# Layer norm, long convolution and gates of a hybrid decoder layer placed into other slots of one loop

**Profiler page.** One profiled execution on the slowest core, in us unless ns is written; L12 is line 12 of the kernel. 1 busy time (PEld: TensorE's weight loads), 2 busy tenths in 40 slices (PEclk: granted clock), 3 DMA queues, 4 the chain that ended last, 5 costly groups with the idle time before them and its releaser, 6 DMA issues.

```text
span 726.6 us, 11105 instructions; the slowest of 8 cores (711.9 to 726.6 us)
## 1 busy us (share of the span) xinstructions
PE 629.3 (87%) x3196; PEld 282.9 (39%) x3196; DVE 435.1 (60%) x640; ACT 391.5 (54%) x588; POOL 173.5 (24%) x222
## 2 busy tenths in 40 slices
PE   4488999999899999999887719778969999999892
PEld 2123444444344444444333204334434444444330
DVE  0457437676677767677788895522136567537365
ACT  4255347776566786676878857442124334434242
POOL 1225102313213231411421666643312000000000
PEclk9868999999999999999999859889998999999998
DMA  8974404517735344353620245485991351050203
GB/s 189 199 195 67 78 19 77 90 37 143 127 60 90 56 70 79 57 90 62 107 37 10 50 97 103 88 141 97 218 239 44 73 203 16 14 193 1 87 31 120
DMA packets 47738, 68.20 MB, mean 94 GB/s; under 512 B 10128, under 2 KB 23824, under 8 KB 47632
## 3 DMA queue, kind: packets, MB, share of 16 engines
q0 software_dynamic: 19616, 28.88, 26.1%
q1 hardware_dynamic: 28064, 38.61, 19.0%
HBM read 79.15 MB, written 10.83 MB: 124 GB/s over the span
## 4 chain that ended last, share of the span: by engine, by line
PE 55%; DMA 12%; DVE 10%; SPq 10%; issue 7%; ACT 5%; POOL 1%; DVEq 1%; ACTq 0%; POOLq 0%
PE psg L413 25%; SPq L1308 8%; PE psg L508 7%; PE psg L447 7%; DMA cvb<-w_pg 5%; DMA xf<-xT_p 4%; PE psg L498 4%; PE psg L496 3%; PE psg L437 3%; DMA T<-taps 2%; PE psg L512 2%; DVE xb L940 1%; DVE xb L935 1%; DVE hb L986 1%; PE psg L397 1%
## 5 line engine op out<-in xcount | busy, mean ns | idle before, releaser
L413 PE MATMUL psg<-uT,ring 128*128 128x512 bf16 x1024 | 241.1, 386 | 4.8 <-DVE uT L868 3.7
L413 PEld LDWEIGHTS psg<-uT,ring 128*128 128x128 bf16 x1024 | 100.2, 99 | 130.1 <-issue 18.4
L1172 POOL TENSOR_TENSOR asq<-aa 128x512 f32<-128x512 f32 x32 | 33.2, 1036 | 242.7 <-ACT aa L691 234.8
L474 PE MATMUL psg<-uT,ring 128*128 128x512 bf16 x256 | 64.5, 412 | 29.4 <-DVE cvb L957 29.4
L447 PE MATMUL psg<-vI,T 128*128 128x512 bf16 x288 | 66.8, 378 | 2.4 <-DMA T<-taps 2.4
L498 PE MATMUL psg<-mixB,cvb 128*128 128x512 bf16 x256 | 62.1, 386 | 0.0
L963 DVE TENSOR_TENSOR hb<-psg,hb 128x512 f32<-128x512 f32 x32 | 22.0, 689 | 53.6 <-PE psg L496 30.4
L474 PEld LDWEIGHTS psg<-uT,ring 128*128 128x128 bf16 x256 | 25.7, 104 | 63.7 <-issue 41.4
L663 ACT ACTIVATE bxt<-psg 128x512 bf16<-128x512 f32 x32 | 42.7, 1333 | 12.4 <-PE psg L413 12.4
L724 ACT ACTIVATE mixB<-hb 128x512 bf16<-128x512 f32 x24 | 15.1, 631 | 59.4 <-DVE hb L963 59.4
L1178 POOL TENSOR_TENSOR cv<-cv,accQ 128x512 f32<-128x512 f32 x32 | 41.1, 1312 | 22.8 <-DVE cv L950 20.0
(11 more groups left out here) (199 smaller groups left out, 1051.4 us busy)
## 6 DMA issues: line engine op xcount, KB each, us to landing
ring<-w_in POOLq DMA_DIRECT2D x40, 256.0 KB, 6.7
T<-taps POOLq DMA_DIRECT2D x32, 288.0 KB, 4.6
hb<-xT_p SPq DMA_DIRECT2D x32, 256.0 KB, 6.1
yT_p<-hb SPq DMA_DIRECT2D x32, 256.0 KB, 2.3
xf<-xT_p SPq DMA_DIRECT2D x6, 1024.0 KB, 28.8
vI<-vch SPq DMA_DIRECT2D x128, 32.0 KB, 1.9
cvb<-cvb SPq DMA_DIRECT2D x128, 32.0 KB, 3.0
cvb<-w_out POOLq DMA_DIRECT2D x12, 256.0 KB, 5.8
```

Of the source, the lines that this page charges most:

```text
L413: i = pe.matmul(ps[:], lhsT=w[:, kc * 128:(kc + 1) * 128], rhs=uT[:, kc, nt * TN:(nt + 1) * TN], start=(kc == 0), stop=(kc == 7))
L474: i = pe.matmul(ps[:], lhsT=slot_of(p)[:, kc * 128:(kc + 1) * 128], rhs=uT[:, kc, nt * TN:(nt + 1) * TN], start=(kc == 0), stop=(kc == 7))
L1172: pool.tensor_tensor(out=a2[u % 2][:], in0=aa[u % 2][:], in1=aa[u % 2][:], op=ALU.mult).then_inc(p_a2, 1)
```

**Timings so far.**

| what | value |
|---|---|
| time, median of 3 runs (lowest to highest) | 725.21 us (724.45 to 726.47) |
| span of the profiled execution, slowest core | 726.6 us (711.9 to 726.6 us over the cores) |
| busy over the span: TensorE, VectorE, ScalarE, GpSimd | 629.3, 435.1, 391.5, 173.5 us |
| TensorE busy, 0 to 50 us and 50 to 100 us | 28.39 and 44.66 us, granted clock 0.87 and 0.89 |
| DMA share, 0 to 50 us and 50 to 100 us | 0.94 and 0.36 |
| slot 0 of the loop starts; last projection of the loop ends (timeline) | near 92 us; 415 us |
| TensorE busy, 100 to 350 us | 50.00, 47.63, 50.00, 50.00, 50.00 us of 50 each, clock 1.00 |
| TensorE busy, 430 to 490 us | 17.45, 15.42, 14.56 us of 20 each, clock 0.79, 0.84, 0.84 |
| TensorE busy, 600 to 680 us | 38.30 and 40.00 us of 40 each |

**Computes.**

```python
u = _rmsnorm(h, g_norm)
z = u @ w_in                                   # 1024 -> 5120: a_val, a_glu, a_gate, b_x, b_gate
v = a_val * sigmoid(a_glu)
v, new_a = _causal_dwconv(v, buf_a, w_dw_a, b_dw_a)          # 31 taps: the long convolution
v = silu(_layernorm(v, ln_g, ln_b)) * silu(a_gate)           # norm over the 1024 channels
xb, new_b = _causal_dwconv(b_x, buf_b, w_conv_b, b_conv_b)   # 4 taps
r = sigmoid(xb @ w_r + b_r); i = sigmoid(xb @ w_i + b_i)     # 8 heads of 128
log_a = -8 * r * softplus(-lam); a = exp(log_a)
bx = sqrt(-expm1(2 * log_a)) * (i * xb)
h_t = a_t * h_(t-1) + bx_t                                   # scan over the tokens
yb = h_t * silu(b_gate)
h = h + concat([v, yb]) @ w_out
h = h + (p @ w_pe) * sigmoid(h @ w_pg)
y = _rmsnorm(h, g_final)
```

**Patch.**

- The remaining a units go into slots 1 to 17 and the long convolution into slots 1 to 20; its statistics are taken in slot 21.
- Center and rescale of the layer norm go into slots 22 to 29 (four units per slot), its SiLU into slots 23 to 30, and four a_gate projections with their products into each of the slots 24 to 31. The gate block after the loop is gone.
- From slot 23 on the root of 1 - a^2 is taken as exp(0.5 ln(.)) and one slot later; up to there it stays a square root, for two slots at once.
- The spread of v before the long convolution and the return after the layer norm are one DMA of 128 rows per group in place of four of 32 rows; for this the channels lie on the partitions as 4 * channel + phase, in taps, constants and the block matrix too.
- x and y are stored tile by tile in memory, and the first tile is loaded in four DMAs in place of eight.
- In the head one of eight squares goes to GpSimd, and the sums are carried further before TensorE, which takes 2 matmuls in place of 4 for tiles 1 to 3. The norm factors stay in their PSUM bank.
- w_out, w_pg and w_pe are loaded in slots 22 to 31. The copies of the old sample states go from the middle of the loop to the store of the results, and the sample's small work moves behind the loop.

```diff
 
 A_AT = [[] for _ in range(NU)]
 for _k in range(8, 32):
-    A_AT[1 + (_k - 8) * 23 // 24].append(divmod(_k, 4))
+    A_AT[1 + (_k - 8) * 17 // 24].append(divmod(_k, 4))
 A_FIRST = [(c, nt) for nt in range(NT) for c in range(2)]
 A_NO = {a: n for n, a in enumerate(A_FIRST + [a for l in A_AT for a in l])}
 CONV_AT = [[] for _ in range(NU)]
 for _i in range(NU):
-    CONV_AT[1 + 28 * _i // 32].append(_i)
+    CONV_AT[1 + 20 * _i // 32].append(_i)
+U_ST = 21
+U_CEN, U_LN, U_GT = 22, 23, 24
 
 
...
-        return slice(kc * SEQ + t * TN, kc * SEQ + (t + 1) * TN)
+    def xcols(kc, t, n=1):
+        return slice((8 * t + kc) * TN, (8 * t + kc + n) * TN)
 
...
                 else:
-                    for j in range(4):
-                        pe.wait_ge(*((p_xadd, 2 * t - 1 + j) if j < 2 else (v_xadd, 2 * t - 3 + j)))
-                        i = pe.matmul(ps[:], lhsT=ones32[:], rhs=xsq[t % 2][2 * j][:], start=(j == 0), stop=(j == 3))
+                    pe.wait_ge(p_xadd, 4 * t)
+                    for j in range(2):
+                        i = pe.matmul(ps[:], lhsT=ones32[:], rhs=xsq[t % 2][4 * j][:], start=(j == 0), stop=(j == 1))
                 i.then_inc(e_xs, 1)
 
             def xstat_s():
...
@@ -581,30 +583,32 @@
                 a_unit(1, t)
             bx(0)
             for u in range(NU):
-                late = not A_AT[u] and u > 0
+                late = U_ST <= u < U_GT
                 if u < NU - 1 and not late:
                     bx(u + 1)
                 conv_b(u)
                 if u < NU - 1 and late:
                     bx(u + 1)
-                if u == 29:
+                if u == U_ST:
                     channel_stats()
-                if u == NU - 1:
-                    gate(0)
-                    gate(1)
+                if u >= U_GT:
+                    gate(4 * (u - U_GT))
+                    gate(4 * (u - U_GT) + 1)
                 for c, nt in A_AT[u]:
                     a_unit(c, nt)
                 for i_ in CONV_AT[u]:
                     conv_a(i_)
                 gates(u)
                 inproj(32 + u // 4, u % 4, ("bg", u), e_bg)
-            for n in range(2, NU):
-                gate(n)
-            held.clear()
+                if u >= U_GT:
+                    gate(4 * (u - U_GT) + 2)
+                    gate(4 * (u - U_GT) + 3)
+                if u == U_CEN + 7:
+                    held.clear()
             for s in range(NT):
                 for m in range(8):
                     mixed(s, m)
-                    if (s, m) == (0, 6):
+                    if (s, m) == (1, 0):
                         sample_gates()
                     if (s, m) == (1, 6):
                         sample_stats()
...
                     act.wait_ge(e_xs, t - 1)
-                for kc in range(8):
+                for kc in range(8 if t == 0 else 7):
                     if t == 0:
-                        act.wait_ge(d_x0[kc], 16)
+                        if kc % 2 == 0:
+                            act.wait_ge(d_x0[kc // 2], 16)
                     elif kc % 4 == 0:
                         act.wait_ge(d_x[2 * t + kc // 4], 16)
                     act.activation(out=xsq[t % 2][kc][:], in_=xf[t][:, kc, :], func=AF.Square).then_inc(a_sqx, 1)
@@ -640,9 +645,7 @@
                 act.wait_ge(e_xs, t + 1)
                 act.activation(out=ps[:], in_=ps[:], func=AF.Ln, scale=1.0 / D, bias=EPS).then_inc(a_lnx, 1)
                 act.wait_ge(a_lnx, t + 1)
-                if t >= 2:
-                    act.wait_ge(v_uT, 8 * (t - 1))
-                act.activation(out=rbc[t % 2][:], in_=ps[:], func=AF.Exp, scale=-0.5).then_inc(a_rbx, 1)
+                act.activation(out=ps[:], in_=ps[:], func=AF.Exp, scale=-0.5).then_inc(a_rbx, 1)
 
             def root_xs():
...
@@ -685,6 +688,10 @@
                 act.wait_ge(e_i, u + 1)
                 ps_i = bank_of[("i", u)]
                 act.activation(out=ps_i[:], in_=ps_i[:], func=AF.Tanh, scale=0.5, bias=dcol(D_HBI, c)).then_inc(a_thi, 1)
+
+            def gate_exp(u):
+                c = u // 4
+                ps = bank_of[("r", u)]
                 act.wait_ge(a_thr, u + 1)
                 if u >= 2:
                     act.wait_ge(v_hb, u - 1)
@@ -699,6 +706,12 @@
             def gate_sqrt(u):
                 act.wait_ge(p_a2, u + 1)
                 act.activation(out=a2[u % 2][:], in_=a2[u % 2][:], func=AF.Sqrt, scale=-1.0, bias=1.0).then_inc(a_a2, 1)
+
+            def gate_root(u):
+                act.wait_ge(p_a2, u + 1)
+                act.activation(out=a2[u % 2][:], in_=a2[u % 2][:], func=AF.Ln, scale=-1.0, bias=1.0).then_inc(a_lnr, 1)
+                act.wait_ge(a_lnr, u - U_CEN + 1)
+                act.activation(out=a2[u % 2][:], in_=a2[u % 2][:], func=AF.Exp, scale=0.5).then_inc(a_a2, 1)
 
             def silu_gate(n):
                 c, nt = divmod(n, 4)
...
             act.wait_ge(v_dec, 3)
             bx_copy(0)
             for u in range(NU):
+                late = u >= U_LN
                 if u < NU - 1:
                     bx_copy(u + 1)
-                if u % 2 == 0 and u >= 2:
+                if 2 <= u <= U_CEN and u % 2 == 0:
                     gate_sqrt(u - 2)
                     gate_sqrt(u - 1)
-                if u == 29:
+                if u == U_ST:
                     act.wait_ge(e_st, 1)
                     act.activation(out=mean2[:], in_=bank_of[("mean",)][:], func=AF.Square).then_inc(a_msq, 1)
+                if U_LN <= u < U_LN + 8:
+                    silu_ln(4 * (u - U_LN))
+                    silu_ln(4 * (u - U_LN) + 1)
+                if u >= U_GT:
+                    silu_gate(4 * (u - U_GT))
+                    silu_gate(4 * (u - U_GT) + 1)
                 for c, nt in A_AT[u]:
                     tanh_glu(c, nt)
                 for i_ in CONV_AT[u]:
                     conv_out(i_)
-                gate_exp(u)
+                gate_tanh(u)
+                if not late:
+                    gate_exp(u)
+                if U_LN <= u < U_LN + 8:
+                    silu_ln(4 * (u - U_LN) + 2)
+                    silu_ln(4 * (u - U_LN) + 3)
                 tanh_bg(u)
-                if u == 29:
+                if u >= U_GT:
+                    silu_gate(4 * (u - U_GT) + 2)
+                    silu_gate(4 * (u - U_GT) + 3)
+                if late:
+                    gate_exp(u)
+                    gate_root(u - 1)
+                if u == U_ST:
                     act.wait_ge(v_var, 1)
                     act.activation(out=rstd[:], in_=rstd[:], func=AF.Ln, bias=EPS).then_inc(a_lnv, 1)
                     act.wait_ge(a_lnv, 1)
                     act.activation(out=rstd[:], in_=rstd[:], func=AF.Exp, scale=-0.5).then_inc(a_rstd, 1)
-                if u == 30:
-                    for n in range(4):
-                        silu_ln(n)
-            gate_sqrt(NU - 2)
-            gate_sqrt(NU - 1)
-            for n in range(4, 8):
-                silu_ln(n)
-            for n in range(NU):
-                silu_gate(n)
-                if n + 8 < NU:
-                    silu_ln(n + 8)
-                if n == 3:
-                    act.wait_ge(e_sz, 32)
-                    act.activation(out=bxs[:], in_=s8(psM[:, M_BX:M_BX + 128]), func=AF.Copy).then_inc(a_smp, 1)
-                    act.activation(out=gs[:], in_=s8(psM[:, M_BG:M_BG + 128]), func=AF.Silu).then_inc(a_smp, 1)
-                    act.activation(out=ths[:], in_=s8(psM[:, M_AG:M_AG + 128]), func=AF.Tanh, scale=0.5).then_inc(a_smp, 1)
+            gate_root(NU - 1)
             for s in range(NT):
                 for m in range(8):
                     half_h(s, m)
...
                 xb_bias(u)
-                if u == 30:
-                    for n in range(4, 8):
-                        center(n)
+                if U_CEN <= u < U_CEN + 8:
+                    center(4 * (u - U_CEN))
+                    center(4 * (u - U_CEN) + 1)
                 if u >= 2:
                     lru(u - 2)
-                if u == 29:
+                if u == U_ST:
                     dve.wait_ge(a_msq, 1)
                     dve.tensor_tensor(out=rstd[:], in0=bank_of[("e2",)][:], in1=mean2[:], op=ALU.subtract).then_inc(v_var, 1)
+                if u >= U_GT:
+                    gated(4 * (u - U_GT))
+                    gated(4 * (u - U_GT) + 1)
+                if U_CEN <= u < U_CEN + 8:
+                    center(4 * (u - U_CEN) + 2)
+                    center(4 * (u - U_CEN) + 3)
                 for c, nt in A_AT[u]:
                     glu(c, nt)
                 for i_ in CONV_AT[u]:
                     gather_stats(i_)
                 b_first(u)
                 bg_silu(u)
-                if u == 29:
-                    for n in range(4):
-                        center(n)
-            for n in range(8, 12):
-                center(n)
+                if u >= U_GT:
+                    gated(4 * (u - U_GT) + 2)
```

(174 more changed lines are left out.)

105 lines of the change are left out of this document (47 added, 58 removed).

**Outcome.** The edit hardly moved the run time (-0.43%).

The changed kernel took 723.76 us as median of 20 runs, the kernel before 726.56 us in the same comparison; the ratio is 0.9957 (95% interval 0.9939 to 0.9975), so the change wins about 3 us of 726.

What follows compares the result with a forecast made beforehand. TensorE was taken to bound the loop, and a layer norm, return and product chain the part after. Savings of 14 us (loop and gates), 6.0 (w_pg), about 7 (head) and about 1 (last norm) made 28 us: 697 us, range 685 to 717.

Steps and rivals of the forecast that it cites:

- the move into the slots: Loop and gate block: 412 us before, 398 us after, including some 10 us for late taps and seam; saves 14 us.
- What bounds the kernel: TensorE bounds the loop; after it TensorE waits for the chain of layer norm, return transfer and product.
- Slots 0 to 20: Loop slots with 1134 matmuls of 512 columns, eight per 1.72 us: 244 us, staying bound by TensorE.
- late taps and the seam: Loop and gate work: an allowance of some 10 us on top of the slots' sum of 388 us.
- Slots 21 to 23: Slots with little TensorE work, set by VectorE and GpSimd: about 8 us each, 24 us.
- Slots 24 to 31: Late slots with 11.6 us of matmuls, ScalarE busy 14 to 15 us; taken as 15 us each, 120 us.
- Banks handed on late: Slots 24 to 31: the allowance by which ScalarE's 14 to 15 us per slot was taken as 15 us.
- the sum itself: ScalarE per late slot: one copy, four SiLU, four of 0.58, gates and root, two or three table loads: 14 to 15 us.
- The other side: Slower case: convolutions wait for taps, late slots take 17 us through banks; 24 + 16 us more, 737 us; chance of slower 0.10.
- the 24 us for taps: Slower case, loop: closer convolutions wait for their taps in the twelve slots that hold two, 2 us each.
- Head: Start of the kernel: x in whole tiles and half the fp32 matmuls gain about 7 us.
- After the start of the mixed projection: Kernel's last part: the 6.0 us wait for w_pg goes by loading early, and the last norm gains about 1 us.

**Why the prediction missed.**

Forecast was 697 us, 28 us faster; measured was a ratio of 0.9957, 3 us faster. The direction was right, the size was not, and the sign comes from the head and from the part behind the mixed projection, 4.4 us each: the move into the slots, forecast at 14 us less, made loop and gates 6.4 us longer. The main cause is the slots 24 to 29: they took 18.1 us each in place of the 15 us that I had counted, because the mean of the layer norm holds one of seven PSUM banks there. With the mean copied to SBUF and that bank freed in slot 21 the same kernel took 703.77 us against 728.71 us of the kernel before, inside the range that was forecast (685 to 717 us). How the loss arises: between the first long convolution and the mixed projection TensorE idled 4 us less than before (40.1 against 44.2 us), but its 1851 matmuls took 367.3 us in place of 356.9. The low clock came back behind the short waits: the granted clock was 0.87 over the last 163 us of that stretch, where the kernel before had 0.82 over its last 89 us.

- **What bounds the kernel (right).** Loop on TensorE, gate block on a chain of other engines. But the chain of the gate block was taken as given, and its largest link was not looked up: VectorE's product waited 37.8 us for the return transfers, whose 16 issues per chunk cost 0.64 us each in the queue. With one transfer per row group and nothing else the kernel before took 715.20 us, 13.5 us less. That removed the three later waits of TensorE in the gate block, 11.9 us together; the first and longest, 17.5 us, stayed.
- **Slots 0 to 20 (held, but for slot 0).** Said: 244 us of matmuls and some 10 us for late taps and the seam. From the short convolution of slot 1 to that of slot 21 it took 342.59 - 90.59 = 252.0 us for 1112 matmuls, 239 us at 1.72 us for eight; the largest loss is one wait of 3.7 us for taps, behind which nine matmuls took 4.00 us instead of 2.11. Slot 0, up to the short convolution of slot 1, took 8.3 us, in the kernel before 6.7, as 16 matmuls in it took 5.07 us instead of 3.61. Loop and gate block before were put at 412 us from a start near 92 us; the short convolution of slot 0 started at 88.28 us, so it was 415 us.
- **Slots 21 to 23 (mis-sized).** Said: 24 us; took 372.90 - 342.59 = 30.3 us. The longest wait of TensorE there, 7.1 us, is for VectorE's bias and cast of slot 23, which stand in its order behind a step that waited 2.3 us for ScalarE's root, a scan and two centers, and beside GpSimd's rescale; the cast itself took 1.29 us instead of 0.43.
- **Slots 24 to 31 (the step that failed).** Said: 15 us each, from ScalarE's busy time, 120 us in all; took 505.82 - 372.90 = 132.9 us, 18.1 us in each of slots 24 to 29 and 24.2 us in the last two, where the bank is back in the round. "Banks handed on late" was allowed for by rounding up, not by counting: ten banks per slot in a round of six put the next projection on the bank of gate r, which ScalarE's Exp frees near the end of its slot: 2.8 us of idle per slot, and behind it eight matmuls in 2.67 to 3.57 us instead of 1.89. The granted clock from 373 to 482 us was 0.87, and 0.98 in the same slots with seven banks. ScalarE was busy 80 of 109 us: the sum itself, 13 us a slot, was about right, but it set nothing. The control settles it: with the mean copied to SBUF but the bank held the kernel took 726.89 us (ratio 0.9976), with the bank given back 703.77 us (ratio 0.9646), each ratio to the kernel before on its own chip. A second and smaller part is GpSimd's rescale, which slows VectorE beside it: with it cut to 8 of 512 columns and the bank still held these slots took 16.3 us and the kernel 714.06 us. That the slots of the seven-bank kernel come to 14.6 us, near the 15 of the sum, is in part luck: VectorE is busier there than ScalarE, 82 against 78 of 88 us.
- **The other side.** Its mechanism, late slots of 17 us because three engines wait for each other through the banks, is what happened; the 24 us for taps that were to come with it did not, so the time stayed just under that of before and not at 737 us. I had the right rival and gave it too small a chance.
- **Head (mis-sized).** Said: 7 us; took 4.4 us. The six loads of x land after 21.8 us in place of 28.8, but TensorE then waits 9.8 us for GpSimd's sums of squares where it waited 11.8 us for VectorE's, and 3.8 us for weights where it waited 1.1 us. On the kernel with row-group transfers, the head with tile order and norm factors in PSUM brought 715.20 - 709.27 = 5.9 us.
- **After the start of the mixed projection (mis-sized).** Said: 6.0 + 1 us; took 4.4 us. The wait of 6.0 us for w_pg is gone. One wait of 1.1 us for ScalarE's bf16 copy is new, and TensorE's busy time there is 0.6 us longer; the waits for that copy (2.0 us) and for a sum of squares (2.8 us) were there before. What the last norm gave was not measured by itself.

Balance of the two profiled executions: -4.4 (head) + 6.4 (loop and gates) - 4.4 (rest) = -2.4 us, from 726.6 to 724.2 us. The parts without the move are worth some 19 us (709.27 against 728.71 us), the move with six banks costs about 16 of them, and with seven banks the whole reaches 24.9 us.

The halved rate fits what the Trainium skill says on "TensorE: Matmul & The Clock Gate" (section "What's actually happening"): it lists two states of the array, 1.2 GHz after idleness and 2.4 GHz after sustained work. The trace agrees in this place: eight matmuls in 3.57 us behind a gap of 2.82 us, 1.89 us elsewhere.

**What to carry to other kernels.**

When work is interleaved over several engines, count the buffers given out per round and see whose release the next taker gets; a long-lived value in one bank of a small ring shifts every later pairing, and adding up busy times does not show it. A wait of a matmul on an instruction whose result it does not read is the mark of this. Before a stage is taken apart, look up what its slowest link waits for: here a quarter of the issues in one queue was worth 13.5 us, without any move.

**What the runs showed of the hardware.**

- GpSimd's passes over SBUF slowed VectorE where both of its inputs lie in SBUF: in the late slots of the changed kernel the product of two SBUF tiles took 1.32 us on average beside the rescale, and 0.68 with the rescale cut to 8 of 512 columns, the scan 1.97 and 1.28, the center with one input in PSUM 0.68 and 0.69. Beside four rescales in a row one such product of the kernel before took 4.07 us. Read from the SBUF copy of the mean, the center itself rose to 0.84 us with seven banks and 0.75 us with six. A cast with a single SBUF input and an SBUF output was hit too: 1.31 us beside GpSimd's work and 0.43 otherwise. The Trainium skill, on "SBUF — State Buffer" (section "SBUF: two separate sides"), gives the reason: the two engines share one pair of ports under an exclusive lock, which VectorE needs for two SBUF inputs or in a 2-port perf mode. The trace agrees for the operations with two SBUF inputs; whether the cast ran in that mode no run shows.
- In the head, the scaling of x by its norm factor took 945 ns with the factor in SBUF and 743 ns with the factor in PSUM, on average. The medians are the same, 747 and 743 ns; with the factor in SBUF single ones took up to 1762 ns, with it in PSUM none more than 749. So it is not the operation that is slower from SBUF but what it meets there, and keeping the factor in its bank saved time as well as a buffer.
- A short gap of TensorE costs twice: in the changed kernel some 2.8 us of idle was followed by 0.8 to 1.7 us more for the next eight matmuls (2.67 to 3.57 us instead of 1.89).
